# First attention: three heads' reciprocals in one VectorE instruction, and both adaLN tiles of a step behind the fourth head's scaling

### What does this kernel compute?

```
q = rope_2d(...)                 # 16 heads of width 64, 4 key/value heads
for each block n of 128 queries: # 8 blocks
    s_win = q @ k[window of 384 keys] * scale   (masked to |distance| <= 128)
    s_ctx = q @ k_ctx[256 keys] * scale
    p = softmax([sink, s_ctx, s_win])[1:]
    o = p @ [v_ctx, v_window]
y = (o * silu(g)) @ w_out_c
```

### Which lines change?

VectorE no longer takes a reciprocal in each slot. In the slot behind the third head's exponential one instruction takes the reciprocals of heads 0, 1 and 2 together ([128 x 3]); the fourth head's stays by itself, in the slot where it was. GpSimd does no adaLN tile behind the first head's scaling; behind the fourth head's it does two, as long as the list lasts, from step 0 on. Nothing else is changed; 64 of 128 reciprocals go, all 48 adaLN tiles stay.

```diff
@@ GpSimd, loop over s and h
                             did(gpsimd_done, ("P", "c", s, h))
-                            if left and s + h and h in (3, 0):
+                            for _ in range(min(2, len(left)) if h == 3 else 0):
                                 ada_tile(*left.pop(0))
@@ VectorE, loop over u
                             y, b, hh = u - 1, (u - 1) // 4 % 2, (u - 1) % 4
-                            dve.wait_ge(scalar_done, upto("exp", "c", y))
-                            if y >= 8:
-                                dve.wait_ge(gpsimd_done, upto("P", "c", y // 4 - 2, hh))
-                            v.reciprocal(RC[b][:, hh:hh + 1], SU[b][:, hh:hh + 1]).then_inc(vector_done, 1)
-                            did(vector_done, ("rc", "c", y))
+                            if hh >= 2:
+                                h0 = 0 if hh == 2 else 3
+                                dve.wait_ge(scalar_done, upto("exp", "c", y))
+                                if y >= 8:
+                                    dve.wait_ge(gpsimd_done, upto("P", "c", y // 4 - 2, hh))
+                                v.reciprocal(RC[b][:, h0:hh + 1], SU[b][:, h0:hh + 1]).then_inc(vector_done, 1)
+                                did(vector_done, *[("rc", "c", y - hh + x) for x in range(h0, hh + 1)])
```

### What did one profiled run look like?

The page is one execution under the profiler, slowest core; times in us unless marked ns, Lnnn a source line. Parts: engine busy times, 40 slices in busy tenths (PEclk is TensorE's granted clock), DMA queues, the critical chain, the costliest instruction groups (busy, mean ns, idle before and its releaser), DMA issues. The chain is left out here.

```text
span 2338.0 us, 32528 instructions
## 1 busy us (share of the span) xinstructions
PE 2227.6 (95%) x11183; PEld 1859.4 (80%) x11183; DVE 1589.2 (68%) x2296; ACT 855.1 (37%) x1538; POOL 1531.4 (66%) x1401
## 2 busy tenths in 40 slices
PE   5999999999999999999998988999999999999998
PEld 3788889788888877777876867777788888888887
DVE  4854656668795699986889979877887344444434
ACT  3321112223221688863343337844321222222213
POOL 2755556745994788746789943457788766666652
PEclk9999999999999999999998999999999999999999
DMA  9345445514467556534343476553443211111152
GB/s 368 109 127 169 130 142 164 181 50 154 145 189 235 161 159 172 137 113 166 87 131 96 149 186 162 158 178 106 158 135 90 73 55 54 55 55 54 53 182 90
DMA packets 197729, 314.33 MB, mean 134 GB/s; under 512 B 34044, under 2 KB 86968, under 8 KB 196288
## 3 DMA queue, kind: packets, MB, share of 16 engines
q1 hardware_dynamic: 161520, 221.43, 33.1%
q10 hardware_dynamic: 36048, 90.82, 10.4%
HBM read 251.34 MB, written 60.85 MB: 134 GB/s over the span
## 5 line engine op out<-in xcount | busy, mean ns | idle before, releaser
L1405 PE MATMUL PS<-HXH,WH 128*128 128x512 f32 x1664 | 660.3, 397 | 33.0 <-DVE HXL L2866 5.6
L1406 PE MATMUL PS<-HXL,WH 128*128 128x512 f32 x1664 | 652.6, 392 | 0.0
L1407 PE MATMUL PS<-HXH,WL 128*128 128x512 f32 x1664 | 652.3, 392 | 0.0
L1233 POOL TENSOR_SCALAR WH<-RAW 128x512 fp32r<-128x512 f32 x400 | 317.9, 795 | 423.7 <-PE PS L1407 289.2
L1236 POOL TENSOR_TENSOR WL<-RAW,WH 128x512 fp32r<-128x512 f32 x400 | 570.1, 1425 | 33.4
L1405 PEld LDWEIGHTS PS<-HXH,WH 128*128 128x128 f32 x1664 | 315.4, 190 | 107.1 <-POOL WL L1236 5.7
L1406 PEld LDWEIGHTS PS<-HXL,WH 128*128 128x128 f32 x1664 | 315.7, 190 | 66.2 <-issue 1.9
L1407 PEld LDWEIGHTS PS<-HXH,WL 128*128 128x128 f32 x1664 | 315.1, 189 | 66.8
L3166 DVE TENSOR_TENSOR Y<-PS,Y 128x1024 f32<-128x1024 f32 x56 | 68.4, 1224 | 101.0 <-PE PS L1407 101.0
L1382 POOL TENSOR_SCALAR PB<-PB,RC 128x640 f32<-128x640 f32 (+1 forms) x128 | 98.7, 779 | 51.5 <-DVE RC L3383 51.4
L1405 PE MATMUL PS<-AHH,WH 128*128 128x512 f32 x320 | 124.9, 390 | 0.8 <-ACT Y L2393 0.4
(11 more groups left out here) (413 smaller groups left out, 4813.1 us busy)
## 6 DMA issues: line engine op xcount, KB each, us to landing
RAW<-in_ada_w SPq DMA_DIRECT2D x160, 256.0 KB, 2.8
RAW<-in_w_in_ab SPq DMA_DIRECT2D x88, 256.0 KB, 2.7
XX<-XR ACTq DMA_DIRECT2D x4, 4096.0 KB, 14.2
RAW<-in_w_in SPq DMA_DIRECT2D x56, 256.0 KB, 2.6
RAW<-in_w_ffn_in SPq DMA_DIRECT2D x112, 128.0 KB, 2.2
RAW<-in_w_ffn_out SPq DMA_DIRECT2D x54, 256.0 KB, 3.4
XR<-XX ACTq DMA_DIRECT2D x3, 4096.0 KB, 13.4
RAW<-in_w_in_c SPq DMA_DIRECT2D x40, 256.0 KB, 2.6
```

Of the source, the lines that this page charges most:

```text
L1233: g.tensor_scalar(WH[:, sw, 0:m], raw_of(n)[:, 0:m], 1.0, 0.0, ALU.mult, ALU.add).then_inc(gpsimd_done, 1)
L1405: mm(out, wh, xh, start=first, stop=False, **kw)
L1406: mm(out, wh, xl, start=False, stop=False, **kw)
L1407: return mm(out, wl, xh, start=False, stop=last, **kw)
```

### How long did it take before?

| | |
|---|---|
| median of three executions | 2337.87 us |
| the profiled execution, its span | 2339.76 us, 2338.0 us |
| engines busy over the span | PE 95%, DVE 68%, ACT 37%, POOL 66% |
| first attention, first and last L3373 | 775.0 and 1024.6 us |
| L3383, the reciprocals | 128, median 158 ns |
| L1382, the scalings | 128, median 802 ns |
| TensorE clock granted, mean of the execution | 0.984 |

### What happened to the run time?

New time over old: 1.0025, so close to no change.

The change makes the kernel slower: 2345.05 us (median of 8, 2342.89 to 2350.87) against 2339.41 us for the kernel before on the same chip (8, 2336.22 to 2340.55). The ratio is 1.0025, 95% interval 1.0016 to 1.0035, or +3.7 to +8.2 us. The forecast was 2346.2 us, with 0.77 on slower. The profiled executions took 2339.76 us (span 2338.0) and 2346.07 us (span 2344.2).

The account below looks back on a forecast made before the run. A closed round through reciprocal, four scalings and the 4.79 us behind them was taken to bound ordinary attention steps: 8.7 - 0.5 + 0.1 = +8.3 us on 2337.87 gave 2346.2 us, range 2339.5 to 2349.5.

Parts of the forecast that it names:

- Part 2, the longer chain: Ordinary steps: scalings wait for the third head's reciprocal, making 13 rounds 8.2 us each instead of 7.53, +8.7 us.
- What bounds the attention now: Attention: VectorE and TensorE nearly full, GpSimd close behind; 4.79 us from fourth scaling's end to next third-head reciprocal.
- Part 3, tiles hidden: GpSimd behind the fourth scaling: two adaLN tiles end before the next scaling, 0.6 us to spare.
- Part 4, the gate: Seven steps with VectorE's gate: VectorE's sum holds, one reciprocal saved in each, -0.5 us.
- Part 1, the price of a reciprocal: VectorE in attention: 64 reciprocals gone at 0.07 us each, at most 4.5 us were VectorE's sum all that counts.
- The rival built on VectorE's sum: Attention: VectorE's sum still decides, so 64 reciprocals are won, 4.5 us, 2333.4 us; chance 0.08.
- The late low part made up: Ordinary rounds: VectorE makes up the late first low part, rounds 7.78 us, +2.8 us, 2340.7; chance 0.15.
- GpSimd falling behind: Ten rounds with tiles: two slow additions in a row add 1.1 us each, +19 us, 2357; chance 0.04.

Follow-up runs that it names:

- experiment 1: Changed kernel with GpSimd's adaLN tiles back in their old places, so the triple reciprocal alone; 2413.69 us, one execution.
- experiment 3: Changed kernel with each scaling taking only the last 320 columns of a head's block, the others left unscaled; 2334.97 us.
- experiment 4: Changed kernel with each scaling taking only the last 512 of a head's 640 columns, 128 left unscaled; 2341.29 us.
- experiment 2: Kernel before with both adaLN tiles moved behind the fourth scaling, one reciprocal per head kept; 2338.51 us, ratio 0.9997.
- experiment 5: Changed kernel with reciprocals of heads 0 and 1 together, 2 and 3 singly (96 of 128); 2339.1 us, ratio 1.0000.
- late products with pairs: Changed kernel with heads 0 and 1 in one reciprocal, 2 and 3 singly, and a step's last two tiles' products one slot later; 2351.94 us, ratio 1.0046.

### Why was the prediction right, and where it was off?

- *Part 2, the longer chain*, carried the forecast and was right in each link: 0.27 us to the first scaling (0.26 predicted), four scalings in 3.16, 4.79 behind them, 8.19 to 8.22 in all 13 rounds (8.2 predicted), +8.8 us (+8.7). Experiments 1, 3 and 4 moved the end of the fourth scaling by -1.1 to +2.2 us, and the round followed it one to one down to the floor. Read backwards, the chain had next to no slack even before: in step 12, 2.83 + 4.79 is the 7.62 us from 874.21 to 881.83, and in steps 26 to 28, without tiles, 2.59 or 2.60 are followed by 4.87 to 4.89.
- *What bounds the attention now* has a misreading that the sum did not need. It says that GpSimd's adaLN work does not set the length of the ordinary steps, by the mean of 7.53 us. In the later steps of each group with tiles (2 to 4, 12 and 20) it does: before, all that GpSimd waited for between 795 and 818 us was itself,

```profile
POOL ATMP L1267 <- POOL PB L1382: 1.0, 6, 0.2
```

  and its four scalings and two tiles fill the 7.61 us from step 12's second scaling at 874.67 to step 13's at 882.28. That is why these rounds took 7.6 us and those without tiles 7.47, and why the fourth scaling of step 12, which the prediction took as its example, was only just in time. With the change every first scaling waits for the triple reciprocal, so the forecast round holds all the same.
- *Part 3, tiles hidden*, was right: the two tiles end 0.55 us ahead of the next scaling (0.6 predicted), and experiment 2 shows the move alone to be free.
- *Part 4, the gate*, failed: the term of -0.5 us was mis-sized, -1.2 measured, and its reason was wrong as well. I counted seven reciprocals at 0.07. In the two gate steps without tiles, where nothing else changed, the steps went from 8.74 and 8.73 to 8.73 and 8.69: 0.01 and 0.04. The rest, 1.1 us in five steps, is the gate that no longer meets a running product: L2692 itself lost 0.25 to 0.27 us three times and 0.08 twice, 0.9 in all. The earlier trace rows held both the long gate and the long addition; I read from them a risk for GpSimd, and not that the gate too was paying.
- The rest of Part 4 was near enough: the steps with 512 keys and the steps behind a gate changed by 0.2 us together, and the tail by 0.03 (0.1 predicted). The first steps gave 0.2 us that I had not counted.
- *Part 1, the price of a reciprocal*, mattered nowhere. The rival built on VectorE's sum is refuted. The Trainium skill (Perfetto Trace Analysis, "Optimizing Scalar/DVE Operations") says that grouping can improve throughput if the engine is saturated; in this kernel, with VectorE 96% busy, it did not: where the chain has slack (experiments 3 and 5) fewer reciprocals leave an ordinary round where its floor was, to within 0.05 us. The remark of the Trainium skill in the same section that breaking up instructions may let work be completed sooner is limited to a VectorE that is not saturated but causes bubbles on other engines, so by its words it does not cover this case; the bubbles did come, on VectorE itself, which now idles 0.40 and 0.35 us in a round for high parts.
- *The late low part made up* is refuted by the third low part, which waited 0.35 us for its own high part (881.14), so the 4.79 us stayed whole. *GpSimd falling behind* did not occur: every first scaling waited for its reciprocal and none for a tile.

The sum was +8.3 us and the attention gave +7.2: of the 1.1 between, the gate is 0.7, the first steps 0.2, the small steps 0.2.

The time came out closer than the difference, and that is luck. The forecast of 2346.2 us stood on a median of 2337.87 us for the kernel before, which came out at 2339.41; on that one it would have been 2347.7. The medians differ by 5.6 us, and the +8.3 forecast lies just above the interval of +3.7 to +8.2.

### What carries over to other kernels?

Before merging small instructions on a busy engine, follow the last consumer of the merged results. Here seven hundredths of a microsecond saved per reciprocal stood against 0.6 us by which the last of four scalings came later, and the chain had at most a tenth of slack. Measure the round through all engines and the slack at its tightest hand-over first; work taken from an engine that is 96% busy is not yet won, if another engine's order ends the round within a tenth of it.

### What did the runs show of the hardware that was not expected?

- The order in which VectorE's gate and GpSimd's work start decides who pays: a gate that starts 0.24, 0.42, 0.52 or 0.59 us before a running product ends takes 0.08, 0.27, 0.36 or 0.43 us more, and one that starts first, if only by 0.03 us, takes none.
- A change of the round can cost clock as well. With rounds of 10.4 us (experiment 1) TensorE was granted half its clock in ten stretches within the attention, 26 in the execution (123.2 us together), against one and 13 (76.4) before; with rounds of 8.2 us there was one, as before. It is not the length of the round alone: with rounds of 7.8 us (late products with pairs) there were six. What in those rounds lets the clock fall was not tried.
- A reciprocal of [128 x 3] takes 0.17 us against 0.16 for [128 x 1], and the next instruction starts 0.08 to 0.09 instead of 0.07 us behind it.
